# Hybrid attention and retention step: the passes over head pairs in a finer order, ring of six blocks and six split parts

## What was changed

- The ring has six blocks instead of seven, and six split parts are kept instead of four (8 KB per partition either way).
- The block order within a pass changes: three of the four "vz" blocks come between "k0" and "k1" of the first head, the first three later blocks between "k0" and "k1" of the second, the next three between "v0" and "v1" of the first.
- TensorE takes the split blocks a quarter at a time, with a vz or wide block between quarters; value_rows and values of the pair before come after three and four vz blocks. The turned queries are kept by ScalarE before the second key block is split, and VectorE multiplies the sampled token's blocks between the splits of the next split block.
- The same interleaving for the last eight "qr" blocks with the first two "kvc" blocks.
- Four of the cache copies (1 MB each) move from behind the passes into them, one more a pass.

```diff
@@ -41,9 +41,9 @@
 ROWS = 2 * OWN
 NKEYS = T + NG1 + ROWS
 TB = T // P
-SLOTS = 7
+SLOTS = 6
 CG = 512
-PARTS = 4
+PARTS = 6
 
 
 def slopes():
@@ -61,11 +61,11 @@
     for p in range(PAIRS):
         a, b = 2 * p, 2 * p + 1
         later = [("qk", 8 * p + 8 + i) for i in range(8)] if p < PAIRS - 1 else [("qr", i) for i in range(8)]
-        out += [("k0", a), ("k1", a)] + [("vz", 4 * p + i) for i in range(4)]
-        out += [("k0", b), ("k1", b)] + later[0:3]
-        out += [("v0", a), ("v1", a)] + later[3:6]
+        out += [("k0", a)] + [("vz", 4 * p + i) for i in range(3)] + [("k1", a), ("vz", 4 * p + 3)]
+        out += [("k0", b)] + later[0:3] + [("k1", b)]
+        out += [("v0", a)] + later[3:6] + [("v1", a)]
         out += [("v0", b)] + later[6:8] + [("v1", b)]
-    out += [("qr", i) for i in range(8, 12)] + [("kvc", 0)] + [("qr", i) for i in range(12, 16)] + [("kvc", b) for b in range(1, 4)]
+    out += [("kvc", 0)] + [("qr", i) for i in range(8, 12)] + [("kvc", 1)] + [("qr", i) for i in range(12, 16)] + [("kvc", 2), ("kvc", 3)]
     out += [("wk", i) for i in range(16)]
     out += [("zr", i) for i in range(16)]
     for i in range(4):
@@ -280,6 +280,9 @@
     def multiplied(kind, i):
         return s_fma, tiled_no[kind, i] + 1
 
+    def next_big(p):
+        return ("k0", 2 * p + 2) if p < PAIRS - 1 else ("kvc", 0)
+
     def loaded(b):
         i = index[b]
         return s_w[i % SLOTS], 16 * (i // SLOTS + 1)
@@ -344,9 +347,9 @@
                 mm = pe.matmul(out, w[:, k, :], u_near[:, k, :], start=(k == 0), stop=(k == KD - 1))
             mm.then_inc(s_wused, 1)
 
-        def all_columns(b, bank):
-
-            for kk in range(4):
+        def all_columns(b, bank, these=range(4)):
+
+            for kk in these:
                 n = 4 * split_no[b] + kk
                 pe.wait_ge(s_lo, n + 1)
                 for k in range(4 * kk, 4 * kk + 4):
@@ -484,39 +487,56 @@
             later = [("qk", 8 * p + 8 + i) for i in range(8)] if p < PAIRS - 1 else [("qr", i) for i in range(8)]
             if p:
                 pe.wait_ge(s_vev, 2 * p - 1)
-            all_columns(("k0", a), 1)
+            all_columns(("k0", a), 1, (0,))
             if p == 0:
                 norm_columns()
+                all_columns(("k0", a), 1, (1,))
+                turn_wide(p)
             else:
+                turn_wide(p)
+                all_columns(("k0", a), 1, (1,))
+                pe.wait_ge(s_owna, p + 1)
+                vz(4 * p)
+            all_columns(("k0", a), 1, (2,))
+            if p == 0:
+                pe.wait_ge(s_owna, p + 1)
+                vz(4 * p)
+            vz(4 * p + 1)
+            all_columns(("k0", a), 1, (3,))
+            vz(4 * p + 2)
+            if p:
                 value_rows(p - 1)
             near_columns(("k1", a), ps[:, 1, 256:256 + NG1 + 1])
             sample_wide(p)
-            turn_wide(p)
+            vz(4 * p + 3)
             if p:
                 values(p - 1)
-            pe.wait_ge(s_owna, p + 1)
-            for i in range(4):
-                vz(4 * p + i)
-            if p:
                 pe.wait_ge(s_vev, 2 * p)
-            all_columns(("k0", b), 3)
+            all_columns(("k0", b), 3, (0,))
             pe.wait_ge(s_vzn, p + 1)
             turn_rows(vz_n, 2, s_tvz)
+            all_columns(("k0", b), 3, (1,))
+            pe.wait_ge(s_vzt, p + 1)
+            wide(*later[0])
+            all_columns(("k0", b), 3, (2,))
+            wide(*later[1])
+            all_columns(("k0", b), 3, (3,))
+            wide(*later[2])
             near_columns(("k1", b), ps[:, 3, 256:256 + NG1 + 1])
             sample_vz(p)
-            pe.wait_ge(s_vzt, p + 1)
-            for blk in later[0:3]:
-                wide(*blk)
             pe.wait_ge(s_kev, 2 * p + 1)
-            all_columns(("v0", a), 1)
+            for kk in range(3):
+                all_columns(("v0", a), 1, (kk,))
+                wide(*later[3 + kk])
+            all_columns(("v0", a), 1, (3,))
             scores(p)
             near_columns(("v1", a), ps[:, 1, 256:256 + NG1 + 1])
-            for blk in later[3:6]:
-                wide(*blk)
-            all_columns(("v0", b), 3)
+            for kk in range(2):
+                all_columns(("v0", b), 3, (kk,))
+                wide(*later[6 + kk])
+            all_columns(("v0", b), 3, (2,))
             probs(p)
-            for blk in later[6:8]:
-                wide(*blk)
+            all_columns(("v0", b), 3, (3,))
             near_columns(("v1", b), ps[:, 3, 256:256 + NG1 + 1])
 
         def quad(q, before=None):
@@ -621,12 +641,12 @@
         def turned(m):
             pe.wait_ge(s_mfree, misc_no[m] + 1)
 
-        def head_kv(b):
-            if b == 0:
-                pe.wait_ge(s_vev, H)
-                pe.wait_ge(s_qrs, 1)
-                pe.wait_ge(s_vn, PAIRS)
-            for kk in range(4):
+        def head_kv(b, these=range(4)):
+            for kk in these:
+                if b == 0 and kk == 0:
+                    pe.wait_ge(s_vev, H)
+                    pe.wait_ge(s_qrs, 1)
+                    pe.wait_ge(s_vn, PAIRS)
                 n, k = 4 * split_no["kvc", b] + kk, 4 * b + kk
                 pe.wait_ge(s_lo, n + 1)
                 hi, lo = parts[:, 0, n % PARTS, :], parts[:, 1, n % PARTS, :]
@@ -663,12 +683,9 @@
         sample_wide(PAIRS)
         values(PAIRS - 1)
         pe.wait_ge(s_qr, 1)
-        for i in range(8, 12):
-            wide("qr", i)
-        head_kv(0)
-        for i in range(12, 16):
-            wide("qr", i)
-        head_kv(1)
+        for i in range(8):
+            head_kv(i // 4, (i % 4,))
+            wide("qr", 8 + i)
         turn_wide(PAIRS + 1)
         sample_wide(PAIRS + 1)
         head_kv(2)
@@ -792,9 +809,6 @@
             if p == 0:
                 act.wait_ge(s_rms, 1)
             wide_rows(p)
-            split_until(split_end(("k0", 2 * p + 1)))
-            if p:
-                value_rows(p - 1)
             act.wait_ge(s_tqk, p + 1)
             if p:
                 act.wait_ge(s_sc, p)
@@ -802,12 +816,14 @@
             act.activation(q_t, ps[:, 0, 0:3 * ROWS].rearrange("p (g c) -> p g c", g=3), ACT.Copy)
             act.activation(k2_t[:, :, 0:OWN], ps[:, 0, 3 * ROWS:4 * ROWS].rearrange("p (s c) -> p s c", s=2), ACT.Copy)
             act.drain().then_inc(s_owna, 1)
+            split_until(split_end(("k0", 2 * p + 1)))
+            if p:
+                value_rows(p - 1)
             act.wait_ge(*used("vz", 4 * p + 3))
             if p:
                 act.wait_ge(s_o, p)
             act.activation(vz_n, ps[:, 0, 0:2 * P], ACT.Copy, scale=rms_rows)
             act.drain().then_inc(s_vzn, 1)
-            split_until(split_end(("v0", 2 * p)))
             act.wait_ge(s_tvz, p + 1)
             if p:
                 act.wait_ge(s_vst, 16 * 3 * p)
@@ -815,14 +831,14 @@
             act.activation(v2_t[:, :, 0:OWN], turned_vz[:, 0], ACT.Copy)
             act.activation(za_all[:, 2 * p:2 * p + 2, 0:OWN], turned_vz[:, 1], ACT.Copy)
             act.drain().then_inc(s_vzt, 1)
+            split_until(split_end(("v0", 2 * p)))
             if p == 0:
                 for part in range(2):
                     act.activation(stat_a[:, part], (u_hi, u_lo)[part][:, :, A2:T + 1].bitcast(F32), ACT.Copy)
                 act.drain().then_inc(s_own, 1)
             split_until(split_end(("v0", 2 * p + 1)))
             exps(p)
-            if p < PAIRS - 1:
-                split_until(split_end(("k0", 2 * p + 2)))
+            split_until(split_end(next_big(p)))
 
         def ret_q(j):
             act.wait_ge(s_tqk, PAIRS + j + 1)
@@ -1102,31 +1118,34 @@
 
         for p in range(PAIRS):
             later = [("qk", 8 * p + 8 + i) for i in range(8)] if p < PAIRS - 1 else [("qr", i) for i in range(8)]
-            split_until(split_end(("k0", 2 * p + 1)))
+            for j in range(4):
+                split_until(split_end(("k0", 2 * p)) + j + 1)
+                times_sample("vz", 4 * p + j)
             keys(p, 0)
             if p:
                 out(p - 1)
-            for i in range(4):
-                times_sample("vz", 4 * p + i)
             if p == 0:
                 dve.wait_ge(s_x2, 32)
                 dve.scalar_tensor_tensor(out=u_s, in0=u_s, scalar=rs_s, in1=g_bc[:], op0=ALU.mult, op1=ALU.mult)
                 dve.drain().then_inc(s_us, 1)
+            for j in range(3):
+                split_until(split_end(("k0", 2 * p + 1)) + j + 1)
+                times_sample(*later[j])
             split_until(split_end(("v0", 2 * p)))
             keys(p, 1)
-            for blk in later[0:3]:
-                times_sample(*blk)
+            for j in range(3):
+                split_until(split_end(("v0", 2 * p)) + j + 1)
+                times_sample(*later[3 + j])
             split_until(split_end(("v0", 2 * p + 1)))
             softmax_front(p)
             vals(p, 0)
             softmax_back(p)
-            for blk in later[3:6]:
```

(22 more changed lines are left out.)

## The computation

```python
u = rms_norm(h, g_pre)
z = jnp.einsum('bsd,de->bse', u, w_in)
qa, ka, va, za, qr, kr, vr, zr, ga, gb = jnp.split(z, split_points, axis=-1)
...
for g in range(N_GROUPS):
    o, l = dilated_band(q_g, k_g, v_g, DILATIONS[g], WINDOWS[g], slopes[g])
    ...
ya = combine_groups(outs, lses).reshape(B, S, A_WIDTH) * jax.nn.silu(za)
yr, r_new = retention_chunkwise(qr, kr, vr, ret_state, retention_log_decay())
yr = yr * lax.rsqrt(jnp.mean(yr * yr, axis=-1, keepdims=True) + EPS)
yr = (yr.reshape(B, S, R_WIDTH) * g_ret) * jax.nn.silu(zr)
merged = jax.nn.sigmoid(ga) * (ya @ w_a_out) + jax.nn.sigmoid(gb) * (yr @ w_r_out)
h = h + rms_norm(merged @ w_o, g_post)
h = h + jax.nn.sigmoid(h @ w_ple_gate) * (p @ w_ple_proj)
```

## Where the time went without the edit

| | |
|---|---|
| time, median of 3 | 1179.47 us (1177.91 to 1180.12) |
| profiled execution | 1174.51 us |
| its span, slowest core | 1172.5 us (all cores 1151.2 to 1172.5 us) |
| TensorE matmul busy | 1044.0 us, 89% |
| VectorE, ScalarE, GpSimd busy | 692.2 us (59%), 394.2 us (34%), 66.2 us (6%) |
| DMA | 296.08 MB, mean 253 GB/s |
| chain that ended last | TensorE 58%, DMA 16%, VectorE 13%, ScalarE 4%, issue 3% |

### Profiler output for the unedited kernel

One profiled execution on the slowest core, in us unless ns is written; L12 is line 12 of the kernel. 1 busy time (PEld: TensorE's weight loads), 2 busy tenths in 40 slices (PEclk: granted clock), 3 DMA queues, 4 the chain that ended last, 5 costly groups with the idle time before them and its releaser, 6 DMA issues.

```text
span 1172.2 us, 17067 instructions; the slowest of 8 cores (1151.2 to 1172.5 us)
## 1 busy us (share of the span) xinstructions
PE 1044.0 (89%) x5790; PEld 718.7 (61%) x5790; DVE 692.2 (59%) x1099; ACT 394.2 (34%) x687; POOL 66.2 (6%) x95
## 2 busy tenths in 40 slices
PE   3589994999499869999998899999999999989886
PEld 1267793789388748766997555445555555445443
DVE  4827451644354344666588826155576545999796
ACT  3402101110111010112003725055566323778685
POOL 2200010001000100000000010000000000010011
PEclk9889995999599969989999899999999999999999
DMA  8996887789678957799395999379998999999991
GB/s 259 319 294 203 243 231 172 225 214 258 150 246 233 243 184 214 266 260 316 118 351 214 299 276 263 116 193 261 297 297 268 350 305 301 312 337 330 339 301 47
DMA packets 40963, 296.08 MB, mean 253 GB/s; under 512 B 5193, under 2 KB 5217, under 8 KB 8477
## 3 DMA queue, kind: packets, MB, share of 16 engines
q1 hardware_dynamic: 36384, 253.78, 68.0%
q0 software_dynamic: 4496, 41.22, 15.3%
HBM read 290.49 MB, written 26.48 MB: 270 GB/s over the span
## 4 chain that ended last, share of the span: by engine, by line
PE 58%; DMA 16%; DVE 13%; ACT 4%; issue 3%; DVEq 2%; ACTq 2%; POOL 0%; SPq 0%; POOLq 0%
DMA weight_blocks<-w_main 15%; PE ps L371 6%; PE ps L372 6%; PE ps L373 6%; PE ps L401 6%; PE ps L647 5%; PE ps L552 5%; PE ps L658 5%; DVE weight_parts L959 4%; DVE sample_products_wide L979 4%; PE ps L357 3%; PE ps L358 3%; ACT weight_parts L753 3%; PE ps L544 2%; PE ps L344 2%
## 5 line engine op out<-in xcount | busy, mean ns | idle before, releaser
L959 DVE TENSOR_TENSOR weight_parts<-weight_blocks,weight_parts 128x512 fp32r<-128x512 f32 x496 | 335.1, 704 | 224.9 <-ACT weight_parts L753 218.5
L753 ACT ACTIVATE weight_parts<-weight_blocks 128x512 fp32r<-128x512 f32 x496 | 301.8, 630 | 447.1 <-DMA weight_blocks<-w_main 297.9
L401 PE MATMUL ps<-weight_blocks,hen_ret_scores_then_proj 128*64 128x512 f32 (+1 forms) x640 | 130.7, 566 | 21.9 <-DVEq L996 14.3
L371 PE MATMUL ps<-weight_parts,stationary_u_yr_h 128*65 128x512 f32 x320 | 130.3, 407 | 18.7 <-DVE weight_parts L959 16.3
L358 PE MATMUL ps<-scaled_input_high,weight_parts 128*128 128x258 f32 x512 | 134.2, 283 | 0.0
L357 PE MATMUL ps<-scaled_input_high,weight_parts 128*128 128x256 f32 x512 | 133.6, 282 | 0.0
L372 PE MATMUL ps<-weight_parts,stationary_u_yr_h 128*65 128x512 f32 x320 | 127.4, 398 | 0.0
L373 PE MATMUL ps<-weight_parts,stationary_u_yr_h 128*65 128x512 f32 x320 | 127.3, 398 | 0.0
L979 DVE SCALAR_TENSOR_TENSOR sample_products_wide<-weight_blocks,hen_ret_scores_then_proj,sample_products_wide 128x1024 f32<-128x1024 f32 x90 | 117.0, 1300 | 12.1 <-issue 8.2
L401 PEld LDWEIGHTS ps<-weight_blocks,hen_ret_scores_then_proj 128*64 128x64 f32 x640 | 50.1, 153 | 89.0 <-issue 81.2
L357 PEld LDWEIGHTS ps<-scaled_input_high,weight_parts 128*128 128x128 f32 x512 | 97.1, 190 | 0.0
(11 more groups left out here) (246 smaller groups left out, 1224.0 us busy)
## 6 DMA issues: line engine op xcount, KB each, us to landing
weight_blocks<-w_main SPq DMA_DIRECT2D x234, 1024.0 KB, 10.5
_then_absorbed_then_tail<-x_t SPq DMA_DIRECT2D x4, 1026.0 KB, 10.1
weight_blocks<-w_kvc SPq DMA_DIRECT2D x4, 1024.0 KB, 12.0
es_then_rows_then_states<-x_n POOLq DMA_DIRECT2D x4, 1024.0 KB, 10.9
es_then_rows_then_states<-cache POOLq DMA_DIRECT2D x3, 1024.0 KB, 12.7
new<-cache POOLq DMA_DIRECT2D x3, 1016.0 KB, 13.5
es_then_rows_then_states<-state POOLq DMA_DIRECT2D x1, 2048.0 KB, 11.1
rs_out<-es_then_rows_then_states POOLq DMA_DIRECT2D x4, 512.0 KB, 5.6
```

Of the source, the lines that this page charges most:

```text
L371: pe.matmul(out, stat(1, k), hi, start=(k == 0), stop=False)
L401: mm = pe.matmul(ps[s * OWN:(s + 1) * OWN, bank, 0:width], u_near[:, k, OWN:2 * OWN], w[:, kk, s * width:(s + 1) * width], start=(k == 0), ...
L753: act.activation(parts[:, 0, p % PARTS, :], slot(b)[:, (p % 4) * CG:(p % 4 + 1) * CG], ACT.Copy).then_inc(s_hi, 1)
L959: dve.tensor_tensor(parts[:, 1, p % PARTS, :], slot(SPLIT[p // 4])[:, (p % 4) * CG:(p % 4 + 1) * CG], parts[:, 0, p % PARTS, :].bitcast(F3 ...
```

## A guess before measuring

TensorE's idle time (about 20 us a pass) and DMA load were taken to keep a pass of about 111 us from falling much below 91 to 95 us. Gain 30 us, ring loss 5: 25 us less, 1154 us; range 1128 to 1182.

## Timing with the edit

The kernel now needs 1.7% more time.

The changed kernel took 1199.96 and 1193.23 us, 17 us more in the middle than the 1179.47 us before; the ratio on record, to the kernel before, is 1.0171 (95% interval 1.0118 to 1.0225): slower by about 1.7%. TensorE is busy 1069.9 us after and 1044.0 before, an 89% share in both; the other engines are busy for less than before.

The account below looks back on a forecast made before the run.

Parts of the forecast that it names:

- VectorE's multiplications between the splits shorten SyncE's waits for them: In the four head-pair passes: multiplications that free ring slots come between splits, not behind them, shortening SyncE's 156.5 us of waits.
- counter-case: Passes: six slots block loading until VectorE's first value-and-gate multiplication, after the second key block's split; 1190 us; slower: chance 0.17.
- The stall for the value rows: Passes: TensorE waits 51.1 us for ScalarE's value-row copy; half the stall saved, 8 to 9 us a pass, 30 us altogether.
- the clock in the passes: Clock of 0.76 to 0.82 in the stretches with the stall should rise; counted within the half of the stall saved.
- The ring of six blocks: Six blocks starve the late passes more easily, where the DMA engines are 0.98 busy: 5 us lost.
- a later starvation: Part of the case for slower: later starvation costs 10 us, besides a bubble of 6 us a pass.
- the stall merely moved: Condition of the case for 1190 us: TensorE's stall in the passes moves elsewhere instead of shrinking.
- The four cache copies moved into the passes: One more 1 MB cache copy in each pass adds nearly 4 us to the DMA engines' about 86 us of a pass.
- a little: Small gain in the first pass and behind the last, unsized, included in the 30 us of gain.

## Afterwards

### Why the prediction was wrong

The prediction was 1154 us (1128 to 1182) and faster; the kernel took about 1197 us, slower than before by a ratio of 1.0171. The main cause is that ring slots are held by the order of VectorE's program. VectorE multiplies 12 of the 20 weight blocks of a pass with the sampled token, and a block's slot in the ring isn't loaded again before that; these multiplications stand behind splits (where VectorE takes low parts) of blocks that land later. Behind the last pass this place is new with the change. In the passes it was there before, but it holds up more now: the first value-and-gate block stands five instead of four places ahead of the second key block, and the ring has a slot fewer, so that behind that key block no block can be loaded before the first multiplication, where two could before (and one can with seven slots in the new order). Where the four multiplications behind the last pass were freed again, the kernel went from 1.0171 to 1.0050 of the time before, and where all in the passes were put ahead of the splits too, with six slots and six parts kept, to 0.9655 (0.9552 to 0.9758). The kernel before with its multiplications put ahead wasn't run, so how much of the last gain was open to it too isn't known.

By parts of the program, in means over the cores of one trace each: the passes over head pairs (up to the last products of values) took 500.2 us before and 504.0 after. With the old share of SBUF (seven slots, four parts) the new order took 474.3 us, 25.9 less; six slots and six parts took 29.7 of that back. The retention stage behind them (up to the last kvc matmul) grew by 22.7 us (63.0 to 85.7 us), on every core alike. The later stages took 12.6 us less. Sum: −25.9 + 29.7 + 22.7 − 12.6 = +13.9 us in the mean of the cores.

**VectorE's multiplications between the splits shorten SyncE's waits for them: wrong, the step that failed first.** From 60 to 500 us these waits were 146.9 us before and 360.3 after on the slowest cores. The prediction counted it as a gain that a multiplication stands between the splits of the next split block instead of behind all of them. But the wait is for that block to land, and even its first split comes only then; with the multiplied blocks further ahead of it in the ring, and a slot fewer, the queue stood longer. The prediction's own counter-case, below, said so of the first of them.

**The stall for the value rows: the size came near, the reason only in part.** The prediction read from the waits that TensorE stood 17 us in each of three passes for ScalarE's copy of the value rows, since that copy followed the split of a block that loads late, and took 30 us for the better order. The wait fell from 51.1 to 14.3 us, and the clock in the passes rose as said (0.91 to 0.95, from 60 to 500 us). With seven slots and four parts the new order made the passes 25.9 us shorter. But where the copy alone was put ahead of that split in the kernel before, the wait came back as 48.6 us at the turned queries, and the passes were 12.8 us shorter. That suggests that the place where TensorE waited was mostly where the lack of blocks showed. Which statements of the new order earned the 25.9 us wasn't run apart.

**The ring of six blocks: wrong in size, and looked for in the wrong place.** The prediction put 5 us on the slot taken away, in "late passes" where the DMA engines are 0.98 busy; the row that it read is 1000 to 1100 us, long behind the passes. But here a slot was worth something where an engine held it, not where the DMA engines are fully busy. With the old share back, the passes were 29.7 us shorter; in the old order, the new share cost 24.8 us. In the late stages the same trade saves 12 us (600.9 to 588.6 us in the new order, 601.2 to 590.0 in the old). There TensorE's waits for the low parts halved. Before, 620 us to the end:

```profile
PE ps L371 <- DVE weight_parts L959: 19.3, 16, 2.8
```

After:

```profile
PE ps L374 <- DVE weight_parts L975: 8.7, 12, 2.2
```

This wait goes with the parts in every kernel that was run, 18 to 19 us with four and 8 to 10 us with six, in either order. Slots and parts always changed together, though: that the passes lost by the slots and the late stages gained by the parts is argued from the waits of SyncE and TensorE, and wasn't run apart.

**The mechanism by which six slots hurt was named as the counter-case.** The prediction said that the first value-and-gate block is multiplied by VectorE only after the second key block is split, and that with six slots nothing behind that key block can be loaded until then; it put 6 us a pass on it and 10 us on a later starvation, which didn't come: the later stages got 12.6 us shorter. (Its 1190 us doesn't add up with "the stall merely moved": 6 us in each of four passes and 10 us on top of 1179 us make 1213; only with the predicted gain kept, on top of 1154 us, are they 1188.) The chain of the kernel after shows exactly that link (start us, us, what):

```profile
285.09 21.74 DMA weight_blocks<-w_main
306.96 0.64 ACT weight_parts L770
...
308.87 0.75 DVE sample_products_vz L995
309.69 0.75 DVE sample_products_vz L995
310.52 0.75 DVE sample_products_vz L995
```

The key block is issued at 285.1 us and lands 21.7 us later, ScalarE and VectorE split its first quarter, VectorE multiplies the value-and-gate block with which TensorE had been done since 289 us, and only then, at 311.3 us, can its slot go to the next load. These 26 us are about as long as the longest of the waits of SyncE's queue for the multiplications (26.4 us). What shows the link to be the cause is the kernel in which VectorE multiplies each block ahead of the next split, six slots and six parts kept: beside the same kernel without that move, SyncE's waits for the multiplications fell from 351.0 to 13.0 us and the passes from 507.0 to 458.3 us, 12 us a pass, twice what the prediction had priced. A seventh slot softens it: one more block can be under way meanwhile, the DMA share in the passes was 0.92 instead of 0.83 and the passes 29.7 us shorter, with SyncE's waits for the multiplications still at 328.2 us.

The Trainium skill, page Perfetto Trace Analysis, section Optimization Strategy, says that consistent bubbles, a gap that repeats on the engine that should be busy, can mean that there isn't enough SBUF for the next tile. The traces agree in part: seven slots with four parts took 29.7 us off the passes. But with the same six slots the order of VectorE's program took off 48.7 us, so here the number of buffers was the smaller part of it.

**The retention stage was missing from the sum.** The diff interleaves the last eight qr blocks with the first two kvc blocks, and VectorE's program there lets each multiplication wait for one more split. For the last four that is a split of the third kvc block, which ScalarE does only after TensorE has used all eight qr blocks. VectorE stood idle for 28.6 us and TensorE then for 13.9 us, and loading thinned out as well: from 500 to 620 us the DMA share was 0.52 and the granted clock 0.84, where the kernel before has 0.74 and 0.97. Where only these four multiplications were freed of the third kvc block, the stage took 68.4 instead of 85.7 us, the DMA share there was 0.65 and the clock 0.91, and the kernel took 1.0050 instead of 1.0171 of the time before. The same edit with seven slots and four parts took it from 1.0032 to 0.9909. The prediction allowed "a little" gain behind the last pass and never followed the three programs through that stretch. What makes the remaining 5.4 us of the stage (68.4 against 63.0) stays open; in this order it isn't the share of SBUF, as the stage takes 68.7 us with seven slots and four parts.

**The four cache copies moved into the passes** were priced at nearly 4 us a pass as a floor on what the passes could reach. They weren't run apart. With the old share of SBUF, the later stages that they left took 600.9 us against 601.2, so moving them out brought nothing there.

Term by term: for a gain of 30 us stood 25.9 (with seven slots and four parts), for 5 us of loss by the ring stood 29.7, for nothing in the retention stage stood 22.7 of loss, and for nothing in the later stages 12.6 of gain; so the predicted 25 us of gain are 13.9 us of loss in the mean of the cores.

### What to carry to other kernels

When a diff changes the order of statements, follow one buffer through all engines at each place where the order changes: who must let go of it, and what stands ahead of that in the program of the slowest to let go. A release that stands behind a split of a block that isn't loaded yet turns a ring of n buffers into one with fewer, and here the share of SBUF with one slot more was then worth 29.7 us; putting the release ahead of that wait was worth more (48.7 us). A change that shifts memory between two pools is read stage by stage, as the same trade cost 30 us in the passes and saved 12 us in the late stages.

### What the runs showed that was not expected

A wait of 51.1 us that was taken away by a single move, ScalarE's copy of the value rows put ahead of the split of the second key block, came back as 48.6 us at another line, and the passes were still 12.8 us shorter; the totals of waits don't measure what a move brings. With the multiplications ahead of the splits, and so no ring slot held by them, the slowest core loaded 263 GB/s at a DMA share of 0.95 from 60 to 500 us, beside 226 GB/s at 0.81 in the kernel before, and TensorE was busy for 428 instead of 381 of these 440 us: the passes had looked paced by TensorE's stalls, and the load rate and TensorE's busy time rose together once no slot was held.
